# Two-layer transformer block: modulation slabs moved to other slots, PSUM bank rings regrouped, one wait dropped

### Which function is being tuned?

```python
# layer 1
mod = (c_act @ w_mod[l] + b_mod[l])[:, None, :]
shift_m, scale_m, gate_m, shift_f, scale_f, gate_f = jnp.split(mod, 6, axis=-1)
h = rms_norm(x, norm_mix[l]) * (1.0 + scale_m) + shift_m
z = h @ w_in[l]
...                     # windowed attention, RG-LRU, MoBA attention
merged = g[:, :, 0] * p_a + g[:, :, 1] * p_b + g[:, :, 2] * p_c
x = x + gate_m * (merged @ w_out[l])
h = rms_norm(x, norm_ffn[l]) * (1.0 + scale_f) + shift_f
u = causal_dwconv(h @ w_up[l], ffn_conv_w[l], ffn_conv_b[l])
u_gate, u_val = jnp.split(u, 2, axis=-1)
x = x + gate_f * ((jax.nn.silu(u_gate) * u_val) @ w_down[l])
...
# layer 2: the same pattern with ada_w, for attention, SwiGLU FFN, Fourier mixing and experts;
# q and k of the attention are rotated:
out = jnp.stack([x1 * cs - x2 * sn, x2 * cs + x1 * sn], axis=-2)
```

### What does the change do?

The table `mplan` gets new slots and new times for the modulation slabs. A row is ((matrix, group), (slots of its two halves), time of `pe_mods`). Groups 8 and 9 of `w_mod` move from slots 9 to 20 to slots 20 to 23; groups 0 and 1 of `ada[0]` now stand at slots 24 to 30 and both are turned at "x1". Groups 8 to 11 of `ada[0]` and 0 and 1 of `ada[1]` fill slots 75 to 86, and four of these are turned at "x3". The last four stand some slots earlier. The RG-LRU gates take both results from the ring Z_T (banks 5, 6, 7) instead of one from Z_T and one from Z_S (banks 3, 4). In the FFNs the ring F_T has two banks instead of three and F_L two instead of one. `dve_rope` no longer waits for the end of the rope before it.

```diff
-                 ((0, 8), (9, 10), 12), ((0, 9), (18, 20), 22), ((1, 0), (21, 22), 25), ((1, 1), (24, 26), "x1"),
-                 ((1, 2), (42, 44), 47), ((1, 3), (46, 48), 51), ((0, 10), (50, 52), 55), ((0, 11), (54, 56), 59),
-                 ((1, 4), (58, 60), 65), ((1, 5), (63, 64), 68), ((1, 6), (65, 66), 71), ((1, 7), (68, 69), 76),
-                 ((1, 8), (74, 76), 79), ((1, 9), (77, 79), 82), ((1, 10), (80, 82), 85), ((1, 11), (83, 84), "x3")]
-        mplan += [((3, i), (93 + 3 * i, 95 + 3 * i), 97 + 3 * i) for i in range(8)]
-        mplan += [((3, 8), (118, 119), "x4"), ((3, 9), (121, 122), "x4"), ((3, 10), (124, 125), "x4"), ((3, 11), (127, 128), "x4")]
+                 ((0, 8), (20, 21), 23), ((0, 9), (22, 23), 25), ((1, 0), (24, 26), "x1"), ((1, 1), (28, 30), "x1"),
+                 ((1, 2), (42, 44), 46), ((1, 3), (46, 48), 50), ((0, 10), (50, 52), 54), ((0, 11), (54, 56), 58),
+                 ((1, 4), (58, 60), 62), ((1, 5), (63, 64), 66), ((1, 6), (65, 66), 68), ((1, 7), (68, 69), 71),
+                 ((1, 8), (75, 76), 78), ((1, 9), (77, 78), 80), ((1, 10), (79, 80), "x3"), ((1, 11), (81, 82), "x3"),
+                 ((3, 0), (83, 84), "x3"), ((3, 1), (85, 86), "x3")]
+        mplan += [((3, 2 + i), (92 + 3 * i, 94 + 3 * i), 96 + 3 * i) for i in range(6)]
+        mplan += [((3, 8), (111, 113), "x4"), ((3, 9), (115, 117), "x4"), ((3, 10), (119, 121), "x4"), ((3, 11), (123, 125), "x4")]
...
-                    u = take((Z_T, Z_S)[w], "rg", j, w)
+                    u = take(Z_T, "rg", j, w)
...
-        F_G, F_T, F_L = (0, 1, 2, 3), (4, 5, 6), (7,)
+        F_G, F_T, F_L = (0, 1, 2, 3), (4, 5), (6, 7)
...
-            yield from pe_mods((4, 5, 6, 1), 134.5)
+            yield from pe_mods((4, 5, 7, 1), 134.5)
...
-        roped = []
-
...
-            if roped:
-                dve.wait_ge(*(yield from dve_step.of("rope", *roped[-1])))
-            roped.append((key, c))
```

### What did one profiled run look like?

How to read it: one execution, slowest core, us unless ns; L and a number is a source line. 1 busy time by engine, 2 the same in 40 slices (tenths; PEclk the granted TensorE clock), 3 DMA queues, 4 the chain that set the end, 5 groups by cost and what they waited for, 6 DMA issues and landing times.

```text
span 2144.2 us, 30870 instructions
## 1 busy us (share of the span) xinstructions
PE 2069.9 (97%) x12783; PEld 1843.8 (86%) x12783; DVE 1710.7 (80%) x1845; ACT 1259.9 (59%) x1270; POOL 39.9 (2%) x77
## 2 busy tenths in 40 slices
PE   4999999989999999999999999999999999999997
PEld 4888899989998899999998788887888878888886
DVE  6787876898777657787547888897888978898886
ACT  3457743545344355443437677776777767777775
POOL 3001000000000000000000000000000000000000
PEclk8999999999999999999989999999999999999999
DMA  9864565577764437898548899998999989999994
GB/s 310 268 211 116 178 216 187 169 235 250 231 196 133 143 114 232 294 301 298 173 147 285 323 352 362 359 355 323 355 362 354 360 312 358 357 360 365 363 371 153
DMA packets 332802, 580.73 MB, mean 271 GB/s; under 512 B 10357, under 2 KB 150155, under 8 KB 332656
## 3 DMA queue, kind: packets, MB, share of 16 engines
q1 hardware_dynamic: 329152, 572.57, 76.5%
q0 software_dynamic: 3008, 5.78, 1.2%
q10 hardware_dynamic: 496, 0.33, 0.1%
HBM read 577.56 MB, written 1.07 MB: 270 GB/s over the span
## 4 chain that ended last, share of the span: by engine, by line
PE 82%; DVE 10%; ACT 4%; issue 3%; DMA 1%; SPq 0%; DVEq 0%; ACTq 0%
PE bk L631 14%; PE bk L633 14%; PE bk L632 14%; PE bk L625 9%; PE bk L627 9%; PE bk L626 9%; DVE macc L1862 3%; DVE wlo L1835 2%; ACT whi L1255 2%; PE bk L702 1%; PE bk L1147 1%; DVE uc L2181 1%; PE bk L687 1%; PE bk L689 1%; PE bk L688 1%
## 5 line engine op out<-in xcount | busy, mean ns | idle before, releaser
L1835 DVE TENSOR_TENSOR wlo<-raw,whi 128x2048 fp32r<-128x2048 f32 x475 | 1080.8, 2277 | 260.9 <-ACT whi L1255 260.2
L1255 ACT CAST whi<-raw 128x2048 fp32r<-128x2048 f32 x475 | 902.3, 1901 | 400.2 <-PE bk L633 271.3
L625 PE MATMUL bk<-HH,whi 128*128 128x256 f32 x1480 | 428.8, 290 | 7.5 <-DVE HL L1908 5.6
L627 PE MATMUL bk<-HH,wlo 128*128 128x256 f32 x1480 | 419.3, 283 | 0.0
L626 PE MATMUL bk<-HL,whi 128*128 128x256 f32 x1480 | 419.3, 283 | 0.0
L631 PE MATMUL bk<-whi,xh 128*128 128x512 f32 x896 | 357.2, 399 | 4.9 <-DVE wlo L1835 4.9
L633 PE MATMUL bk<-wlo,xh 128*128 128x512 f32 x896 | 351.3, 392 | 0.0
L632 PE MATMUL bk<-whi,xl 128*128 128x512 f32 x896 | 350.8, 391 | 0.0
L625 PEld LDWEIGHTS bk<-HH,whi 128*128 128x128 f32 x1480 | 284.9, 193 | 12.7 <-issue 9.5
L626 PEld LDWEIGHTS bk<-HL,whi 128*128 128x128 f32 x1480 | 284.9, 193 | 1.6 <-issue 1.0
L627 PEld LDWEIGHTS bk<-HH,wlo 128*128 128x128 f32 x1480 | 284.4, 192 | 0.0
(11 more groups left out here) (366 smaller groups left out, 2577.9 us busy)
## 6 DMA issues: line engine op xcount, KB each, us to landing
raw<-in_moe_w SPq DMA_DIRECT2D x336, 1024.0 KB, 6.1
raw<-in_ada_w SPq DMA_DIRECT2D x48, 1024.0 KB, 5.3
raw<-in_ff_w SPq DMA_DIRECT2D x40, 1024.0 KB, 5.3
raw<-in_w_in SPq DMA_DIRECT2D x29, 1024.0 KB, 5.4
raw<-in_w_mod SPq DMA_DIRECT2D x24, 1024.0 KB, 5.7
raw<-in_w_up SPq DMA_DIRECT2D x22, 1024.0 KB, 5.1
raw<-in_attn_w_qkv SPq DMA_DIRECT2D x12, 1024.0 KB, 5.3
raw<-in_w_branch SPq DMA_DIRECT2D x8, 1024.0 KB, 5.3
```

The costliest lines, as they stand in the source:

```text
L625: pe.matmul(o, sh, mh, start=start, stop=False, skip_group_check=True)
L627: return pe.matmul(o, sl, mh, start=False, stop=stop, skip_group_check=True)
L1255: act.copy(whi[k][:, :n], raw[q.slot[i]][:, :n]).then_inc(q.hi_done.mark(g), 1)
L1835: dve.tensor_tensor(wlo[k][:, :n], raw[q.slot[i]][:, :n], whi[k][:, :n].bitcast(F), ALU.subtract).then_inc(q.taken.mark(i), 1)
```

### How fast was the old version?

| what | value |
|---|---|
| time, median of 3 runs | 2146.25 us (2145.53 to 2148.46) |
| the profiled execution's own time | 2145.53 us |
| its span in the profile | 2144.2 us |
| TensorE matmul (PE) busy | 2069.9 us, 97% |
| TensorE weight load (PEld) busy | 1843.8 us, 86% |
| VectorE (DVE) busy | 1710.7 us, 80% |
| ScalarE (ACT) busy | 1259.9 us, 59% |
| mean granted TensorE clock | 0.984 |

### What happened to the run time?

Change in run time: +0.82%.

| | before | after |
|---|---|---|
| time, median | 2146.32 us (2145.53 to 2148.46, 4 runs) | 2163.89 us (2159.96 to 2165.96, 4 runs) |
| ratio | 1 | 1.0082, 95% interval 1.0064 to 1.0099 |
| the profiled execution's own time, its span | 2145.53 us, 2144.2 us | 2167.47 us, 2166.1 us |
| mean granted TensorE clock in it | 0.984 | 0.976 |

A forecast was written before the change was run, and what follows sets the result against it. Up to the experts TensorE was taken to set the pace nearly everywhere. Branch entry 3.8, gaps 1.7 and 2.5, modulations taken out -4.4 and attention 1.0 summed to +4.6 us, hence 2151.0 us, range 2143.5 to 2158.

The forecast's parts named there:

- bank rings count as zero: RG-LRU gates and FFNs: the changed gate banks and FFN banks were counted as costing zero.
- the branch entry: Entry to the branches: a 6.13 us VectorE slab at slot 28, ahead of the last split, stalls TensorE about 3.8 us.
- The strongest rival of the prediction: Mixer: slot 28 slab done in time, VectorE and ScalarE loop shorter by some microseconds, about 2141 us; chance of faster 0.20.
- Serial price: Norm gaps: two more modulations before the FFN norm add 1.7 us, three more before the third norm 2.5 us.
- Given back: Stretches where TensorE sets the pace: five modulations leave them, minus 4.4 us.
- the slab in the attention: Attention: the slab at slot 78 adds about 3 us behind the second query rope, of which about 1 us shows.
- the dropped wait between ropes: Ropes: dropping the wait for the rope before was counted as zero.

### Why was the prediction wrong?

It forecast 4.6 us slower and the change costs 17.6. The direction was right, and two of its mechanisms held at about their size. What failed was the sum: it left out the turns that were made earlier, set the bank rings at nothing without a reason, and took the gaps at full clock. Prices by stage are steps of the lag, that is of how much later the `wlo` instruction of the same weight slab starts than in the kernel before, in one profiled execution of each program.

**The main cause.** Most of the loss comes from the new plan of the modulation slabs ahead of the attention, with the FFN rings that go with it: with that plan and those rings put back, and the rest of the change kept, the kernel took 2149.57 us (1.0019 of before, interval 1.0009 to 1.0028) instead of 2163.89 (1.0082). What stayed in that run's profile is 2.1 us of the gates' bank ring and 5.1 of the gap ahead of the second FFN, less 3.3 given back in the attention and the second FFN. The plan makes TensorE wait for VectorE at places where it had found the data ready, and puts longer rows of one-column matmuls where nothing runs beside them. In the profiled execution, which lost 21.9 us, the parts add up stage by stage: gate projections 1.3, branches 3.15, the gap ahead of the FFN 4.8, up projection 3.8, down projection 5.6, attention -0.8, the gap ahead of the second FFN 5.7, the second FFN -2.0; with the -0.5 of the start that is 21.0 us at the last slab.

**Missed: the turns made earlier.** The prediction priced where slabs and extra modulations land and passed over the third number of each row, the slot at which TensorE turns the accumulator. Several were moved forward by one to five slots, with the slabs left where they were, so TensorE arrives before VectorE has summed. In the down projection it then waited 5.02 and 1.70 us. With those turns alone put back, these waits were gone and the step of the lag in this stage went from +5.6 to -0.7 us; the median of the whole kernel fell by 2.3 us only (to 2161.56, intervals overlapping), so the price of this part rests on the traces. There all five programs with the early turns lost 5.6 to 7.2 us in the stage, and both with the turns of before none. In the up projection TensorE waited 5.16 us, went on at clock 0.50, and VectorE, the busy engine of that stage, ran dry for 4.51 us; with turns and FFN rings put back there, 3.8 us of lag became 0.8. The rows that would have warned of this were in the trace of before: VectorE's waits come to 3.2 us in all in the up projection, and close to turns that were to come earlier TensorE already waits for VectorE's `wlo` (TensorE, up projection and down projection):

```profile
419.89 1.84 PE L702 MATMUL bk<-one,macc 128*128 128x1 f32 x16
...
422.89 0.55 PE L625 MATMUL bk<-HH,whi 128*128 128x256 f32 x1 [1.16 <-DVE wlo L1835]
...
570.09 0.58 PE L625 MATMUL bk<-FH,whi 128*128 128x256 f32 x1 [2.80 <-DVE wlo L1835]
```

**Wrong: "bank rings count as zero".** Taking the second RG-LRU gate from the three-bank ring makes it reuse a bank whose attention output ScalarE copies late: TensorE waits 2.46 us there at 194 us. With only that ring changed up to the end of the branches, 2.05 us of lag stayed there. It does not show in the slabs' starts at first and then comes in the gate projections, with a jump of 1.6 us at the same slab in all seven programs that have the ring. For the FFN rings, a price of their own was not separated from the turns.

**Right in kind, near in size: the branch entry.** The prediction said that 6.13 us of VectorE sums ahead of the last split would stall TensorE by 3.8 us. VectorE's sums took 5.5 us there, TensorE waited 2.55 us at 311.75 us, and the branches lost 3.15; in three other programs with the same plan up to there the clock also fell to 0.50 at about 313 us, and they lost 4.3. The 308.3 us that the prediction gives for TensorE's arrival does not follow from its 0.79 us for two triples, which makes 309.1 and a stall of 3.0; the trace of before has that product at 308.30, and in the changed kernel TensorE came at 309.2. With the slabs back at slots up to 26 the branches lost nothing. But the reason is wider than the order at the split: with the pair moved on to slots 30 and 32 the split was in time, yet the branches lost 7.0 us, because TensorE then waited 4.7 us for a bank that VectorE had still to read. The strongest rival of the prediction, a gain of some microseconds in the mixer, found nothing in the traces to support it: the lag there is -0.41 us at the first slab and -0.53 at slab 22.

**Serial price right, clock left out: the gaps.** Two more modulations ahead of the FFN were to cost 1.7 us and three more ahead of the second FFN 2.5. In a run with the same four modulations in each gap in which the clock held, they cost 1.80 and 2.69 us. In the profile of the changed kernel they cost 4.8 and 5.7, because the granted clock fell to 0.50 during the row of one-column matmuls and the statistics and warming matmuls behind it ran at that rate: ahead of the FFN, 2.84 us of warming matmuls took 4.21. The mis-sized term is the clock, up to 3 us in each gap, and it doesn't come in every run. The trace of before had it already, in the gap ahead of the Fourier norm, where both kernels turn four modulations in a row. The last line is the stretch from 1054 to 1056 us, with busy time and instructions of PE, PEld, DVE, ACT and POOL and then the granted clock, 0.50:

```profile
1048.95 3.70 PE L702 MATMUL bk<-one,macc 128*128 128x1 f32 x32
...
1053.46 3.66 PE L661 MATMUL bk<-one,cst 128*128 128x128 f32 x18
...
1054.00:1056.00 2.00, 2.00 (x11) 2.00 (x11) 1.32 (x4) 1.29 (x4) 0.00 (x0) 0.50 0.07 25
```

The Trainium skill (TensorE: Matmul & The Clock Gate, Part 1) says that in three measured kernels TensorE's clock gate passed half or full rate and nothing between, and that the number of slow matmuls at a kernel's start differs between runs of the same kernel. The clocks of 0.50 and 1.00 in these gaps agree with the first; the same four modulations with and without a fall show a like variation in the middle of a kernel.

**Given back, about as forecast; the slab in the attention, for another reason.** The prediction set 4.4 us for five modulations taken out of stretches where TensorE sets the pace. The second FFN gave back 2.0 us for two of them, near the 1.8 expected. In the mixer, two programs differ up to the end of the branches only in whether two modulations are turned there or in the gap: with them there the lag grew by 2.1 us from slab 22 to 42, without them by 0.4. The attention, where the prediction expected 1.0 us of loss from an extra slab less 0.9 for one modulation taken out, gained 0.8, with two modulations fewer: one went to the gap, one to slot 71. The extra slab was misplaced: it stands ahead of the second query rope (3.11 us at 674.23), not behind it, and VectorE's idle time behind that rope, 3.00 us before, is still 3.88. Other waits paid for the added slabs: between slabs 76 and 91 VectorE was busy for 145.9 us instead of 135.0, while its waits for ScalarE's `rst` fell from 20.5 to 12.8 us and those of the score maxima for TensorE from 14.6 to 11.0. Whether the dropped wait between ropes matters was not tried by itself; no stage that contains it became slower.

### What carries over to other kernels?

Moving work to another slot changes two appointments: when the producer does it and when the consumer claims it. Price the second like the first, by the slack between the producer's end and the consumer's arrival, and where the stage's busy engine is the producer take that slack as none. A ring that gets another user is priced by who reads the bank that comes round, and how late in its own order; a wait hidden under another engine's pace can come out where that engine stops leading. And short matmuls in a gap are not only their own time: look at the granted clock of what runs behind them.

### What did the runs show of the hardware?

A TensorE that is busy without a gap can still lose its clock. In the gaps, the granted clock went from 1.00 to 0.50 during or within 2 us behind a row of 32 one-column instructions (about 3.6 us at full rate) in some executions and not in others. The eight profiled programs have 19 such rows in the three gaps, and the clock fell at 15 of them; ahead of the FFN it fell in the changed kernel and not in the run with the slabs at their old slots. Where two modulations stand there (1.84 us), as in the kernel before, it kept 1.00. The lower rate lasted beyond the row and ended while the 128-column warming matmuls ran: in the changed kernel it was 0.50 from 379 to 385 us.
